# Squaring the MLP rows with one factor read from PSUM, and 13 weight remainders moved from GpSimd to VectorE

## The edit

The square takes one factor from the PSUM bank that ScalarE's relu has read, scaled by the same rstd, and the other from the relu in SBUF: (bank * rstd) * relu(bank * rstd). As the bank is now read after the relu, TensorE's reuse of a bank waits for the square instead of the relu. GpSimd makes only the low parts 31, 39 and 47 of the MLP's halves; the other 13 of its 16 (25, 27, 29, 33, 35, 37, 41, 43, 45, 49, 51, 53, 55) are VectorE's. VectorE's written order is laid out anew.

```diff
         def low_by_pool(i):
-            return i > ROUND and i % 2 == 1
+            return (i > ROUND and i % 2 == 1) if i < MLP_AT[0] else i % 8 == 7 and i < N_OWN - 1

             def squared(g):
                 dve.wait_ge(S["hid_relu"], g + 1)
-                nc.vector.tensor_tensor(hid[g % 4], hid[g % 4], hid[g % 4], ALU.mult).then_inc(S["hid_sq"], 1)
+                nc.vector.scalar_tensor_tensor(out=hid[g % 4], in0=bank(hidden_bank(g)), scalar=own(O_RSTD + 2),
+                                               in1=hid[g % 4], op0=ALU.mult, op1=ALU.mult).then_inc(S["hid_sq"], 1)

             squared(0)
             lows(31, 32)
             squared(1)
-            lows(33, 34)
+            lows(33)
             hidden_low(0)
             hidden_low(1)
+            lows(34, 35)
             squared(2)
-            lows(35, 36)
+            lows(36)
             squared(3)
-            lows(37, 38)
+            lows(37)
             hidden_low(2)
-            lows(39, 40)
+            lows(38, 40)
             hidden_low(3)
             lows(41, 42)
             squared(4)
-            lows(43, 44)
+            lows(43)
             squared(5)
-            lows(45, 46)
+            lows(44, 45)
             hidden_low(4)
-            lows(47, 48)
+            lows(46, 48)
             hidden_low(5)
-            lows(49, 50)
+            lows(49)
             squared(6)
-            lows(51, 52)
+            lows(50)
             squared(7)
+            lows(51)
             hidden_low(6)
-            lows(53, 54)
-            lows(55)
+            lows(52, 53)
             hidden_low(7)
+            lows(54, 55)

             def hidden_half(i, g, q, early=()):
                 if q == 0 and g >= 4:
-                    pe.wait_ge(S["hid_relu"], g - 3)
+                    pe.wait_ge(S["hid_sq"], g - 3)
```

## What the kernel has to compute

```python
def _sq_relu_mlp(h, w1, w2):
    a = jax.nn.relu(h @ w1)
    return (a * a) @ w2

x = x + _sq_relu_mlp(_rmsnorm(x, g_mlp[l]), w1[l], w2[l])
return _rmsnorm(x, g_final)
```

## The kernel as it stood

| what | us |
|---|---|
| median of 3 runs (lowest and highest) | 1216.85 (1214.53 to 1218.05) |
| profiled execution, its own time | 1216.65 |
| its span on the slowest core (core 5) | 1214.8 |
| spans of the 8 cores | 1201.4 to 1214.8 |

### One profiled run, no edit

How to read it: one execution, slowest core, us unless ns; L and a number is a source line. 1 busy time by engine, 2 the same in 40 slices (tenths; PEclk the granted TensorE clock), 3 DMA queues, 4 the chain that set the end, 5 groups by cost and what they waited for, 6 DMA issues and landing times.

```text
span 1214.8 us, 14520 instructions; the slowest of 8 cores (1201.4 to 1214.8 us)
## 1 busy us (share of the span) xinstructions
PE 1141.7 (94%) x5900; PEld 932.3 (77%) x5900; DVE 695.9 (57%) x897; ACT 533.9 (44%) x751; POOL 355.8 (29%) x143
## 2 busy tenths in 40 slices
PE   5999989999999999999999989999999998796986
PEld 1378878888888888888778968887787777575865
DVE  1657784476439552856754383544504246759794
ACT  2443443254424443344422355433425367575662
POOL 0214221341223122312132552000010214666792
PEclk9999999999999999999999989999999999898997
DMA  9985322240223014311333346121202179857890
GB/s 265 258 140 149 103 104 104 70 121 23 102 89 108 19 35 156 96 48 36 136 107 104 110 122 233 64 104 35 101 21 100 40 228 324 301 194 251 285 337 18
DMA packets 30770, 159.21 MB, mean 131 GB/s; under 512 B 4968, under 2 KB 5096, under 8 KB 19056
## 3 DMA queue, kind: packets, MB, share of 16 engines
q1 hardware_dynamic: 24656, 130.36, 34.1%
q10 hardware_dynamic: 6048, 27.92, 7.2%
HBM read 148.79 MB, written 4.23 MB: 126 GB/s over the span
## 4 chain that ended last, share of the span: by engine, by line
PE 69%; DVE 16%; DMA 8%; ACT 3%; issue 2%; POOL 1%; SPq 0%; ACTq 0%; DVEq 0%
PE ps L2221 10%; PE ps L2223 10%; PE ps L2222 10%; DVE act L2046 4%; PE ps L2501 3%; PE ps L2236 3%; DMA raw<-in_w_stream_dram 3%; PE ps L2238 3%; PE ps L2240 3%; PE ps L2478 3%; DMA ctxT<-in_ctx_r_dram 3%; PE ps L2658 2%; PE ps L2660 2%; PE ps L2659 2%; DMA act<-in_own_halves_dram 2%
## 5 line engine op out<-in xcount | busy, mean ns | idle before, releaser
L2221 PE MATMUL ps<-act_hi,w_hi 128*128 128x512 f32 x480 | 191.5, 399 | 3.7 <-POOL w_lo L582 2.4
L2223 PE MATMUL ps<-act_hi,w_lo 128*128 128x512 f32 x480 | 188.3, 392 | 0.0
L2222 PE MATMUL ps<-act_lo,w_hi 128*128 128x512 f32 x480 | 187.8, 391 | 0.0
L580 POOL CAST w_hi<-raw 128x1024 fp32r<-128x1024 f32 x39 | 43.3, 1110 | 424.4 <-PE ps L2223 158.8
L2221 PEld LDWEIGHTS ps<-act_hi,w_hi 128*128 128x128 f32 x480 | 90.5, 188 | 21.3 <-POOL w_lo L582 2.8
L2223 PEld LDWEIGHTS ps<-act_hi,w_lo 128*128 128x128 f32 x480 | 90.5, 189 | 20.4
L2222 PEld LDWEIGHTS ps<-act_lo,w_hi 128*128 128x128 f32 x480 | 90.7, 189 | 16.1
L582 POOL TENSOR_TENSOR w_lo<-raw,w_hi 128x1024 fp32r<-128x1024 f32 x39 | 99.2, 2543 | 3.1
L861 ACT ACTIVATE pt_hi<-ps 128x640 fp32r<-128x640 f32 (+1 forms) x64 | 43.5, 680 | 127.4 <-PE ps L2478 127.4
L1718 DVE TENSOR_TENSOR pt_lo<-ps,pt_hi 128x640 fp32r<-128x640 f32 (+1 forms) x64 | 50.5, 789 | 78.3 <-ACT pt_hi L861 78.2
L635 POOL TENSOR_TENSOR bias<-bias,mask 128x1024 f32<-128x1024 f32 x8 | 18.9, 2381 | 217.8 <-DMA mask<-in_mask_t_dram 139.7
(11 more groups left out here) (473 smaller groups left out, 2816.7 us busy)
## 6 DMA issues: line engine op xcount, KB each, us to landing
act<-in_own_halves_dram SPq DMA_DIRECT2D x54, 1024.0 KB, 8.4
raw<-in_w_stream_dram SPq DMA_DIRECT2D x56, 512.0 KB, 4.0
ada<-in_w_ada_dram SPq DMA_DIRECT2D x4, 2048.0 KB, 29.4
res<-in_w_gate_dram SPq DMA_DIRECT2D x8, 512.0 KB, 4.6
rope_sb<-in_rope_dram ACTq DMA_DIRECT2D x4, 1024.0 KB, 6.3
stage<-in_x_t_dram ACTq DMA_DIRECT2D x8, 512.0 KB, 3.5
wa<-in_kv_halves_dram SPq DMA_DIRECT2D x4, 1024.0 KB, 7.8
qw<-in_q_halves_dram SPq DMA_DIRECT2D x4, 1024.0 KB, 6.4
```

What stands on the lines that cost most here:

```text
L2221: nc.tensor.matmul(out, wh, xh, start=start, stop=False, skip_group_check=onto)
L2222: nc.tensor.matmul(out, wh, xl, start=False, stop=False, skip_group_check=onto)
L2223: return nc.tensor.matmul(out, wl, xh, start=False, stop=stop, skip_group_check=onto)
```

## Forecast, written ahead of the run

The queue of two-operand SBUF work shared by VectorE and GpSimd was taken to bound the MLP. Core 5 gains 15.8 us, core 2 11.6 to a span of 1201.5; plus 1.85 and 0.2 gives 1203.5 us, range 1199 to 1209.

## Timing with the edit

New time over old: 0.9891, so faster.

The changed kernel's first measurement gave a ratio to the kernel before of **0.9891**, 95% interval 0.9864 to 0.9919. It rests on two executions of the changed kernel, 1199.9 us (the profiled one, with spans of 1192.1 to 1198.1) and 1205.54; two more, in which the cores of one die ran disturbed, are left out (with all four the median is 1217.22). Forecast were 1203.5 us and a ratio of 0.989.

The account below looks back on a forecast made before the run.

Parts of the forecast that it names:

- Taking turns: VectorE and GpSimd instructions with two SBUF operands exclude each other: 4.45 + 2.20 = 6.65 us a pair of halves.
- The queue as the bound: MLP: pairs at 6.65 us against TensorE's 5.5, with the eight squares in the same line, bound the stage.
- The head: Start of the MLP up to transposition 1: four TensorE waits of 1.5 to 2.7 us, 1.9 us gained on core 5.
- The clock at its upper level throughout: MLP head on core 5: waits too short to lower TensorE's clock; 2.9 us gained on half 30 and transposition 1.
- The time itself: Whole kernel: 1203.5 us, 1.1% less than before; forecast case given a chance of 0.68.
- The rest and its cover: Behind transposition 1: VectorE's 64 us against TensorE's 74, so the 0.5 and 7.55 us waits and a 2.9 slow clock go.
- the narrowest place: Half 46, low part ready 2.4 us early; rival of a stall there, gone once a load takes 3.37 us, chance 0.17.
- a sign of being wrong: Listed signs: squares of several us, waits ahead of low part 46 or transposition 6, clock 0.50, landings over 3.4 us apart.
- The loads: MLP half loads at 3.1 us each against TensorE's 2.75, yet in time; rival that they become the bound, chance 0.10.
- The sum over both parts of the change: Core 5: 1.9 + 2.9 + 0.5 + 7.55 + 2.9 = 15.8 us; core 2: 11.6 us, then the slowest.
- One size of clock: TensorE's half in the MLP priced at 2.75 us, three groups of 0.92, at the high clock level.
- rival of the prediction: Three rivals: a stall in the middle 0.17, the square held all the same 0.05, the loads become the bound 0.10.

Follow-up runs that it names:

- the square's experiment: Kernel before with only the square's factor taken from PSUM, GpSimd keeping all 16 parts: ratio 0.9944, stage 105.8 us at clock 1.00, 114.7 to 114.9 at 0.81.
- the later runs: Both kernels measured again unchanged, profiled at granted clock 0.81: kernel before ratio 1.0006, stages 119.8 to 121.8 us; changed kernel 0.9978, stages 117.8 to 118.8.
- parts 25 and 27 here: Changed kernel with GpSimd making parts 25 and 27 instead of 31, 39 and 47: ratio 0.9918, stage 99.0 us at 1.00, 110.6 to 110.7 at 0.81.

## Looking back

### Why the prediction came out, and where it did not

*Taking turns: right. The queue as the bound: right only as a whole.* The 6.65 us a pair stand in the square's experiment as a beat of 6.63, and a square of 0.74 us lies inside GpSimd's part. The prediction named two loads on that queue, the pairs at 6.65 us against TensorE's 5.5, and the squares in the same line. It took both to make TensorE wait behind the head: with the squares out and the beat unbroken it waits 1.06 us there on core 5 (stage 105.8 us), and with the 13 parts out and the squares still from SBUF 0.97 us on core 4 and nothing on the other cores (105.5 to 107.2 at 1.00).

*The head: right in its times.* Transposition 1 was forecast 24.8 us after the transposition of x3 (1117.9 against 1093.13) and came 24.7 after it (1115.50 against 1090.80). The waits ahead of low parts 25 and 28 were forecast at 1.5 and 2.7 and are 1.38 and 2.51; transposition 0's 1.5 and transposition 1's 2.5 are 1.18 and 2.21 on core 1 and none and 2.02 on core 5.

*The clock at its upper level throughout: wrong.* On core 5 the matmuls behind the wait of 2.51 us ran at the lower level (the granted clock from 1105 to 1120 us averages 0.77), which is why nothing was left to wait ahead of transposition 0, and half 30 took 4.30 us (1116.03 to 1120.33), not 2.75. That is 1.55 us of the forecast 15.8; the stage shrank by 14.4. Core 2 fell short by as much: 10.2 instead of 11.6, to the same 107.3 us.

*The time itself: in part luck.* By these stages the kernel would have come out near 1205 us, not at 1199.9. The rest is the earlier start of the MLP (2.3 us on core 5, 5.1 on core 2), which is not the change's.

*The rest and its cover: right in that it held, wrong in size.* There is no wait behind transposition 1 on core 5. Half 46 was named as the narrowest place, 2.4 us to spare; it had 0.7. On core 5 its low part was done at 1164.6 and wanted at 1165.28. Core 1 waited 0.20 us and core 0 more, so the wait ahead of low part 46, a sign of being wrong, did show in small:

```profile
1163.01 1.20 PE L2881 MATMUL ps<-act,keys 128*128 128x512 f32 x4 [0.42 <-DVE act L2046]
```

*The loads: no bound, but late.* Highs 38 and 53 wait for their loads:

```profile
1126.79 1.92 ACT L1225 ACTIVATE wb<-act 128x2048 fp32r<-128x2048 f32 x1 [1.04 <-DMA act<-in_own_halves_dram]
...
1174.21 1.92 ACT L1225 ACTIVATE wh<-act 128x2048 fp32r<-128x2048 f32 x1 [0.70 <-DMA act<-in_own_halves_dram]
```

They start 47.4 us apart, 3.16 us a load against the 3.1 forecast, and the loads ended no later than TensorE needed them. But high 38 starts 36.0 us after the transposition of x3, where the forecast had 33.7. Load 38 is issued once half 30 is used, and half 30 ended 1.6 us late by the slow clock. So the miss on the clock went into half 46's cover as well, and 3.37 us a load was no longer the point at which it would stall.

*The sum over both parts of the change* was right for the clock of the profile that it was made from, but for the 1.4 us above, and in it a thing was missed: the two parts are not two gains. Each alone takes the squares' holds out of the way and brings the stage to 105.5 to 107.2 us at 1.00; together they bring no more.

*One size of clock: the step that failed in the later runs.* TensorE's half was priced at 2.75 us for all executions. At 0.81 it takes 3.15 (three groups of 1.05), the shared way is no longer the bound, and the gain falls from 1.1% to 0.2%, since what is left between the kernels is the waits of the head, 7.4 us less 4.9. No rival of the prediction held this.

### What to carry to other kernels

A wait on a small instruction need not be its own fault: look whether the instruction is long because another engine holds what it needs, and who stands in that line. Time the parts of a change one by one: here each alone did the whole work at 1.00, and at 0.81 the square alone was 3 us better than both. Moving work between two engines that exclude each other pays by the holds that end in a wait, and the best share for the slower engine is where the other has nothing of that kind to do (parts 25 and 27 here: 8.3 us better than the change at 1.00, some 7 to 8 at 0.81). A gain that hangs on one engine's pace holds only at that engine's clock: price it at each granted clock that executions show.

### What was not expected of the hardware

A granted clock of 0.81 from some 1040 us to the end, on most cores in most later executions and in none of the first two profiles, at which a group took 1.05 us instead of 0.91 to 0.93, 1.13 to 1.16 times as long. Two waits of 1.4 and 2.5 us, 11 us apart, were followed by the lower level on core 5 and not on core 1, with all but the same waits (1.41, 2.55).
